# Three up slabs of the last gated block multiplied as fp32, transposes in two banks, two more load slots

**Profiler page.** One profiled execution on the slowest core, in us unless ns is written; L12 is line 12 of the kernel. 1 busy time (PEld: TensorE's weight loads), 2 busy tenths in 40 slices (PEclk: granted clock), 3 DMA queues, 4 the chain that ended last, 5 costly groups with the idle time before them and its releaser, 6 DMA issues.

```text
span 604.2 us, 7972 instructions; the slowest of 8 cores (601.7 to 604.2 us)
## 1 busy us (share of the span) xinstructions
PE 579.8 (96%) x3135; PEld 425.3 (70%) x3135; DVE 482.5 (80%) x523; ACT 410.6 (68%) x484; POOL 5.7 (1%) x13
## 2 busy tenths in 40 slices
PE   8999999999999999999999999999999988888996
PEld 8999999999977756655655455656565575555563
DVE  2778877764369877898987798899679999899895
ACT  4765666643358776767775767767667579799774
POOL 1002000000000000000000000000000000000000
PEclk9999999999999999999999999999999999799999
DMA  8999999965679558999999999999999999999940
GB/s 237 324 291 323 329 326 337 310 221 218 218 239 342 186 192 270 321 328 341 335 338 339 332 326 348 334 335 344 320 327 346 339 337 346 316 335 346 338 170 19
DMA packets 27254, 180.10 MB, mean 298 GB/s; under 512 B 4813, under 2 KB 5135, under 8 KB 5585
## 3 DMA queue, kind: packets, MB, share of 16 engines
q1 hardware_dynamic: 27217, 179.59, 88.8%
HBM read 179.31 MB, written 0.26 MB: 297 GB/s over the span
## 4 chain that ended last, share of the span: by engine, by line
PE 71%; DVE 17%; ACT 8%; DMA 3%; issue 1%; SPq 0%; ACTq 0%; DVEq 0%
DVE w_lo L793 13%; PE bank L1242 13%; PE bank L1244 12%; PE bank L1243 12%; PE bank L1479 11%; ACT w_hi L468 5%; PE bank L1481 5%; PE bank L1431 5%; DMA raw<-weights 3%; PE bank L1433 2%; PE bank L1548 2%; PE bank L1379 2%; PE bank L1251 1%; PE bank L1327 1%; PE bank L1324 1%
## 5 line engine op out<-in xcount | busy, mean ns | idle before, releaser
L793 DVE TENSOR_TENSOR w_lo<-raw,w_hi 128x2048 fp32r<-128x2048 f32 x161 | 364.1, 2286 | 40.4 <-ACT w_hi L468 39.4
L468 ACT ACTIVATE w_hi<-raw 128x2048 fp32r<-128x2048 f32 x161 | 302.8, 1908 | 13.3 <-PE bank L1244 8.9
L1242 PE MATMUL bank<-w_hi,x_parts 128*66 128x512 f32 (+3 forms) x268 | 106.5, 397 | 1.0 <-DVE w_lo L793 0.9
L1479 PE MATMUL bank<-x_parts,w_hi 128*128 128x388 f32 x352 | 103.3, 364 | 0.7 <-DVE w_lo L797 0.5
L1244 PE MATMUL bank<-w_hi,x_parts 128*66 128x512 f32 (+3 forms) x268 | 103.7, 387 | 0.0
L1243 PE MATMUL bank<-w_lo,x_parts 128*66 128x512 f32 (+3 forms) x268 | 103.7, 387 | 0.0
L1481 PE MATMUL bank<-x_parts,w_lo 128*128 128x194 f32 x352 | 89.3, 254 | 0.0
L1479 PEld LDWEIGHTS bank<-x_parts,w_hi 128*128 128x128 f32 x352 | 66.4, 189 | 1.3 <-issue 0.7
L1481 PEld LDWEIGHTS bank<-x_parts,w_lo 128*128 128x128 f32 x352 | 67.3, 191 | 0.0
L1242 PEld LDWEIGHTS bank<-w_hi,x_parts 128*66 128x66 f32 (+1 forms) x268 | 37.5, 140 | 25.2 <-DVE w_lo L793 3.0
L1244 PEld LDWEIGHTS bank<-w_hi,x_parts 128*66 128x66 f32 (+1 forms) x268 | 37.3, 139 | 23.4
(11 more groups left out here) (191 smaller groups left out, 593.4 us busy)
## 6 DMA issues: line engine op xcount, KB each, us to landing
raw<-weights SPq DMA_DIRECT2D x169, 1024.0 KB, 16.8
x<-xT SPq DMA_DIRECT2D x1, 776.0 KB, 5.9
sgu_gain<-sgu_gb SPq DMA_DIRECT2D x1, 512.0 KB
spatial_E<-sgu_wT SPq DMA_DIRECT2D x1, 264.0 KB
outT<-x SPq DMA_DIRECT2D x2, 128.0 KB, 2.0
spatial_M<-sgu_wT SPq DMA_DIRECT2D x1, 136.1 KB
p_raw<-pT SPq DMA_DIRECT2D x1, 132.0 KB
cst<-consts SPq DMA_DIRECT2D x1, 68.0 KB
```

The lines of the kernel that those rows point to most:

```text
L468: nc.scalar.activation(w_hi[:, ring(n), :], raw[SLOT[n]][:, :], ACT.Copy).then_inc(hi_ready, 1)
L793: nc.vector.tensor_tensor(w_lo[SLOT[n]][:, :], raw[SLOT[n]][:, :], w_hi[:, s, :].bitcast(F32), ALU.subtract).then_inc(lo_ready, 1)
L1242: nc.tensor.matmul(out, a_hi, w_hi[:, ring(n), c], start=start, stop=False)
L1479: nc.tensor.matmul(bank[b][:, 0:2 * WIN], w_hi[:, f % RING, c], x_parts[:, k, :, :].rearrange("p s t -> p (s t)"), start=(k == 0), stop=False)
```

**Timings so far.**

| | before |
|---|---|
| time, median of 3 runs | 605.32 us (604.79 to 605.79) |
| profiled execution, time | 606.03 us |
| its span, slowest core | 604.2 us (cores 601.7 to 604.2) |
| TensorE busy | 579.8 us, 96% |
| VectorE busy | 482.5 us, 80% |
| ScalarE busy | 410.6 us, 68% |
| loads | 180.10 MB, mean 298 GB/s |
| `w_lo` splits, VectorE | 161, mean 2286 ns |
| `w_hi` splits, ScalarE | 161, mean 1908 ns |
| small ScalarE steps of a job in the last gated block | 595, 364 and 276 ns |
| small VectorE steps of a job there | 406 and 283 ns |
| one fp32r product in the chain at 518 us, in the stretch with the low clock | 0.43 us |
| load share, 220 to 230 and 230 to 240 us | 0.80 and 0.74 |
| last issue of a slab; load share from 580 us on | 557 us; 0.11 of 24 us |
| last `w_hi` split starts | 592.0 us |

**Reference program.**

```python
def swiglu(x, w_gate, w_up, w_down):
    return (jax.nn.silu(x @ w_gate) * (x @ w_up)) @ w_down

def reference(x, ...):
    for i in range(DEPTH):
        ff1 = swiglu(x, ffn_w_gate[i, 0], ffn_w_up[i, 0], ffn_w_down[i, 0])
        x = layer_norm(ALPHA * x + 0.5 * ff1, ln_g[i, 0], ln_b[i, 0])
        ...   # mix: attention and gating (i = 0) or short convolution (i = 1)
        x = layer_norm(ALPHA * x + mix, ln_g[i, 1], ln_b[i, 1])
        ff2 = swiglu(x, ffn_w_gate[i, 1], ffn_w_up[i, 1], ffn_w_down[i, 1])
        x = layer_norm(ALPHA * x + 0.5 * ff2, ln_g[i, 2], ln_b[i, 2])
        x = x + (p[i] @ ple_w_proj[i]) * jax.nn.sigmoid(x @ ple_w_gate[i])
    return x
```

**Modification.** In jobs 1, 4 and 7 of the last gated block the first up slab is not split. A product with a tile of zeros opens the bank (all 128 rows), and four fp32 products with the unsplit positions add to its upper 64 rows. The positions are kept, from the second norm of layer 0 on, in `late_x` and its parts in `late_parts`, laid over the space of attention tensors; the space of `x` then gives two more slots, in use once the second output slab of layer 0's mixer is done. The transposes of even and odd jobs go to two banks, and each waits for the subtraction of two jobs back. How far ahead the slabs are split is counted in split slabs, four ahead as before. One GpSimd instruction makes the zeros.

```diff
+WHOLE_JOBS = (1, 4, 7)
-GROWN = 3
+GROWN, LATE = 3, 2
...
+    LATE_AT = FIRST["mix_out", 0] + 1
...
     DIRECT = {FIRST["q", 0], FIRST["up", 0, 1], FIRST["ple_gate", 0], FIRST["up", 1, 0], FIRST["conv_in", 1],
-              FIRST["mix_out", 0] + 1}
+              FIRST["mix_out", 0] + 1,
+              *(FIRST["up", 1, 1] + 2 * j for j in WHOLE_JOBS)}
...
+    def ahead(n):
+
+        return SPLIT[min(PARTS[n] + RING, len(SPLIT)) - 1]
...
+        for s in range(LATE):
+            add_slot(x_at + s * 4 * SLAB)
+        late_x = nc.alloc_sbuf_tensor_at("late_x", [P, DT, MAIN], F32, offset=padded(x_at + LATE * 4 * SLAB))
...
+            pool.wait_ge(conv_ready, 2)
+            nc.gpsimd.tensor_tensor(zero_r[:, :], ident, ident, ALU.subtract).then_inc(zero_ready, 1)
...
                 for j in range(FJOBS + 1):
                     if j > 0:
                         copy_low(j - 1)
-                    split_to(n0 + 2 * j + 3)
+                    split_to(ahead(n0 + 2 * j - 1))
                     if j > 0:
                         silu(j - 1)
                     if j > 1:
                         inner_high(j - 2)
-                    split_to(n0 + 2 * j + 4)
+                    split_to(ahead(n0 + 2 * j))
...
+            def whole_x_slab(n, b):
+
+                pe.wait_ge(loaded[SLOT[n]], 16 * SLOT_LOAD[n])
+                pe.wait_ge(hi_ready, PARTS[n + 1])
+                nc.tensor.matmul(bank[b][:, :], zero_r[:, :], w_hi[:, ring(n + 1), 0:HALF], start=True, stop=False)
+                for k in range(PER):
+                    last = nc.tensor.matmul(bank[b][0:OWN, :], cols(x, k, "O"), raw[SLOT[n]][:, k * HALF:(k + 1) * HALF],
+                                            start=False, stop=False)
+                last.then_inc(slab_used, 1)
...
             def packed_ffn(layer, half, refresh):
+                pe.wait_ge(zero_ready, 1)
...
                 def turn_inner(j):
                     pe.wait_ge(inner_ready, count + j + 1)
-                    if j >= 1:
-
-                        pe.wait_ge(inner_lo, count + j)
+                    if j >= 2:
+
+                        pe.wait_ge(inner_lo, count + j - 1)
                     for kk in range(2):
-                        last = turn(bank[TURN_BANK][:, kk * MAIN + HALO:(kk + 1) * MAIN],
+                        last = turn(bank[PACKED_TURN_BANK[j % 2]][:, kk * MAIN + HALO:(kk + 1) * MAIN],
                                     inner[0:OWN, j % 2, kk * P:(kk + 1) * P], OWN)
...
-                    packed_x_slab(n0 + 2 * j, 0, PACKED_UP_BANK[j % 3], refresh if j == 0 else None)
+                    if j in WHOLE_JOBS:
+                        whole_x_slab(n0 + 2 * j, PACKED_UP_BANK[j % 3])
+                    else:
+                        packed_x_slab(n0 + 2 * j, 0, PACKED_UP_BANK[j % 3], refresh if j == 0 else None)
```

More of the change, by code:

```diff
@@ L83, in plan_slabs, with plan_slots @@
     return first, n
-def plan_slots(n_slabs, grown_at):
+def plan_slots(n_slabs, added):
+    free = [(0, s) for s in range(RAW)] + added
     slot, after, load = [], [], []
     for n in range(n_slabs):
[L90 to L97, removed]
+        at, s = min(free)
+        free.remove((at, s))
         load.append(slot.count(s) + 1)
         slot.append(s)
-        after.append(free)
+        after.append(at)
+        free.append((n + 1, s))
     return slot, after, load
@@ L117, in build_program @@
     GROWN_AT = FIRST["down", 0, 0] + FT // 2
-    SLOT, SLOT_AFTER, SLOT_LOAD = plan_slots(N_SLABS, GROWN_AT)
+    LATE_AT = FIRST["mix_out", 0] + 1
+    SLOT, SLOT_AFTER, SLOT_LOAD = plan_slots(N_SLABS, [(GROWN_AT, RAW + s) for s in range(GROWN)] +
+                                             [(LATE_AT, RAW + GROWN + s) for s in range(LATE)])
     DIRECT = {FIRST["q", 0], FIRST["up", 0, 1], FIRST["ple_gate", 0], FIRST["up", 1, 0], FIRST["conv_in", 1],
-              FIRST["mix_out", 0] + 1}
+              FIRST["mix_out", 0] + 1,
+              *(FIRST["up", 1, 1] + 2 * j for j in WHOLE_JOBS)}
     SPLIT = [n for n in range(N_SLABS) if n not in DIRECT]
@@ L157, in build_program @@
             add_slot(place(f"slot{s}", SLAB))
-        x = sb("x", [P, DT, WIN])
-        x_parts = sb("x_parts", [P, DT, 2, WIN], F32R)
+        x_size, late_size = 4 * DT * WIN, 4 * DT * MAIN
+        x_at = place("x_space", 3 * DT * WIN)
+        x = nc.alloc_sbuf_tensor_at("x", [P, DT, WIN], F32, offset=x_at)
+        x_parts = nc.alloc_sbuf_tensor_at("x_parts", [P, DT, 2, WIN], F32R, offset=x_at + x_size)
         x_hi, x_lo = x_parts[:, :, 0, :], x_parts[:, :, 1, :]
@@ L187, in build_program @@
         for by_group in (normed, stats6, stats2, dev, shift):
-            by_group["O"] = by_group["M"]
+            by_group["O"] = by_group["L"] = by_group["M"]
         cst = sb("cst", [P, P + ROT_HALF])
@@ L198, in build_program @@
         nsink = sb("nsink", [P, HEADS])
-        amask = sb("amask", [P, WIN])
-        spatial = {g: sb(f"spatial_{g}", [P, GROUPS, MAIN]) for g in "EM"}
+        spatial_at = {g: place(f"spatial_{g}_space", GROUPS * MAIN) for g in "EM"}
+        spatial = {g: nc.alloc_sbuf_tensor_at(f"spatial_{g}", [P, GROUPS, MAIN], F32, offset=spatial_at[g]) for g in "EM"}
+        zero_r = nc.alloc_sbuf_tensor_at("zero_r", [P, P], F32R, offset=spatial_at["M"])
         smask = {g: normed["E"][:, i * MAIN:(i + 1) * MAIN] for i, g in enumerate("EM")}
@@ L214, in build_program @@
         rot_tmp = sb("rot_tmp", [P, HEADS, ROT])
-        kz = sb("kz", [P, KV, WIN])
         qT = p_raw[:, 0:QT * MAIN].rearrange("p (j t) -> p j t", j=QT)
-        vz = {g: sb(f"vz_{g}", [P, KV, P]) for g in "EM"}
+        kz_at, amask_at = 2 * 4 * KV * P, 2 * 4 * KV * P + padded(4 * KV * WIN)
+        heads_at = place("heads_space", amask_at // 4 + WIN)
+        vz = {g: nc.alloc_sbuf_tensor_at(f"vz_{g}", [P, KV, P], F32, offset=heads_at + i * 4 * KV * P) for i, g in enumerate("EM")}
+        kz = nc.alloc_sbuf_tensor_at("kz", [P, KV, WIN], F32, offset=heads_at + kz_at)
+        amask = nc.alloc_sbuf_tensor_at("amask", [P, WIN], F32, offset=heads_at + amask_at)
+        late_parts = nc.alloc_sbuf_tensor_at("late_parts", [P, DT, 2, MAIN], F32R, offset=heads_at)
+        late_hi, late_lo = late_parts[:, :, 0, :], late_parts[:, :, 1, :]
+        late_pack = late_parts[:, :, :, :].rearrange("p k s t -> p k (s t)")[:, :, 0:2 * OWN]
         probs = sb("probs", [P, KV, QT, WIN])
@@ L239, in build_program @@
         bank = [ctx.enter_context(nc.psum_tensor(f"bank{b}", [P, 512], F32)) for b in range(8)]
-        loaded = [sem(f"loaded{s}") for s in range(RAW + GROWN)]
+        loaded = [sem(f"loaded{s}") for s in range(RAW + GROWN + LATE)]
         hi_ready, lo_ready, slab_used = sem("hi_ready"), sem("lo_ready"), sem("slab_used")
@@ L248, in build_program @@
         const_loaded, mixer_loaded, out_stored = sem("const_loaded"), sem("mixer_loaded"), sem("out_stored")
-        kz_cleared = sem("kz_cleared")
+        kz_cleared, zero_ready = sem("kz_cleared"), sem("zero_ready")
         setup_ready, angle_ready, table_ready = sem("setup_ready"), sem("angle_ready"), sem("table_ready")
@@ L303, in build_program @@
         sig_ready, ple_ready, ple_turned = sem("sig_ready"), sem("ple_ready"), sem("ple_turned")
-        TOK = {"E": EARLY, "M": MAIN, "O": OWN}
-        AT = {"E": 0, "M": EARLY, "O": EARLY + HALO}
+        TOK = {"E": EARLY, "M": MAIN, "L": MAIN, "O": OWN}
+        AT = {"E": 0, "M": EARLY, "L": 0, "O": HALO}
         WIDE_BANKS = ((0, 1), (2, 3))
         UP_BANK, TURN_BANK = (0, 1), 7
-        PACKED_UP_BANK = (0, 1, 2)
-        FIRST_DOWN_BANKS, DOWN_BANKS = {"E": (4, 5), "M": (6, 7)}, {"M": (1, 3), "O": (3, 5)}
-        FIRST_X_BANKS, X_BANKS = {"E": (0, 0, 1), "M": (2, 1, 3)}, {"M": (7, 6, 2), "O": (7, 7, 2)}
+        PACKED_UP_BANK, PACKED_TURN_BANK = (0, 1, 2), (7, 4)
+        FIRST_DOWN_BANKS, DOWN_BANKS = {"E": (4, 5), "M": (6, 7)}, {"M": (1, 3), "L": (1, 3), "O": (3, 5)}
+        FIRST_X_BANKS, X_BANKS = {"E": (0, 0, 1), "M": (2, 1, 3)}, {"M": (7, 6, 2), "L": (7, 6, 2), "O": (7, 7, 2)}
         ADDED_BANKS = (7, 2)
@@ L316, in build_program @@
         ROWS_BANK, ROWS_AT = 3, HALF - GROUPS
-        PLE_GROUP = ("M", "O")
+        PLE_GROUP = ("L", "O")
         Q_BANK, SU_BANK, KV_BANKS, SV_BANKS = 6, 7, {"E": 4, "M": 2}, {"E": 5, "M": 3}
@@ L353, in build_program, with kept @@
         PIECE = SLAB // HEAD
+        def kept(buf, g):
+            late = {id(x): late_x, id(x_hi): late_hi, id(x_lo): late_lo}
+            return late[id(buf)] if g in "LO" else buf
         def cols(buf, k, g):
-            return buf[:, k, AT[g]:AT[g] + TOK[g]]
+            return kept(buf, g)[:, k, AT[g]:AT[g] + TOK[g]]
         def quad(buf, h, g):
-            return buf[:, h * PER:(h + 1) * PER, AT[g]:AT[g] + TOK[g]]
-        def high_cols(g):
-            return slice(AT[g], AT[g] + TOK[g]) if g != "O" else slice(0, OWN)
+            return kept(buf, g)[:, h * PER:(h + 1) * PER, AT[g]:AT[g] + TOK[g]]
```

(71 more changed lines are left out.)

**After the run.** Change in run time: -0.61%.

The changed kernel is faster: ratio 0.9939 to the kernel before, 95% interval [0.9919, 0.9959], that is 605.31 x 0.9939 = 601.6 us. The profiled execution took 601.21 us, its slowest core a span of 599.4 us (604.2 before). Five of the seven executions of the changed kernel fell into a slower state, in which one die shows a lower granted clock, and on one chip every execution did so, of the kernel before too, nearly always on the second die alone, so that the numbers from that chip are spans of the first die (cores 0 to 3), given as the median over all their executions.

The account below looks back on a forecast made before the run. The splitting engines, ScalarE and VectorE, were taken to bound the last gated block at 5.10 us a job. 605.3 - 6.6 (three saved splits) + 1.0 (jobs where TensorE becomes the limit) = 599.7 us, range 597.0 to 602.7.

Parts of the forecast that it names:

- the splits that were to bring 5.6 us net: Last gated block: three jobs each lose one split, sparing VectorE 6.6 us and ScalarE 5.7 us, both on the path.
- the bank that was to bring little: Last gated block: a second transpose bank removes the loop holding jobs at 5.1 us; alone it brings little, engines being full.
- both splitting engines were full at 5.1 us a job: Last gated block, 522 to 563 us: summed work a job is 5.06 us on ScalarE and 5.1 on VectorE, against 5.10.
- The clock that I named and did not count: Clock 0.81 at 505 to 520 us, possible win uncounted; falling longer or elsewhere it costs 7.6 us, 607.3; slower 0.04.
- less 1.0: Last gated block: 1 us taken off the gain for jobs where TensorE (4.3 us) becomes the limit, VectorE needing 4.5.
- TensorE's price of an fp32 slab: Last gated block: four fp32 products at 0.43 plus a zero product of 0.24, 1.96 us against 1.92 for a split slab.
- the loads free of waits, with 9 us in reserve: After 240 us nobody waits for a load; the last slab is split some 9 us after the loads end.
- The slots alone give nothing: Two slots fill load time idle around 220 to 240 us and protect the load reserve; no time by themselves.

**Why the prediction held in its range, and which steps failed.**

The forecast was faster, 599.7 us in 597.0 to 602.7; measured were 601.6 us. The direction and the range held, but by luck: the splits that were to bring 5.6 us net brought nothing, and the bank that was to bring little brought the whole gain.

**The main cause is the second transpose bank.** With two banks alone, without the fp32 slabs and the slots, the kernel took 602.3 us against 606.4 (ratio 0.9933); with the whole change, beside it, 602.2. With the slots alone it took 606.1, and with the fp32 slabs and the slots but one bank it took as long as before (605.1 against 605.0 us, spans of four cores). I had said that the second bank alone would bring little, since both splitting engines were full at 5.1 us a job. This is the step that failed. The 5.10 us was the loop itself: transposes, high part, low part, the small subtraction that frees the bank, transposes again. With two banks VectorE alone sets the pace, and its job takes 4.93 us. I had added durations (2 x 2.2 + 0.41 + 0.28 = 5.1), but those of successive instructions overlap: from start to start the small steps take 0.33 and 0.20 us, not 0.41 and 0.28. In the same way ScalarE's job takes 4.5 us where I had added up 5.06 (its rows with banks alone, 516.13 to 520.63 us). So in the loop VectorE had 0.17 us a job to spare and ScalarE 0.6. And I looked at the steady jobs only: the second pair of transposes waited behind a full queue of splits, 7.23 us after the first, against 4.73 with two banks. The two together are 2.5 + 8 x 0.17 = 3.9 us, and the stretch from the block's first split to the norm fell from 82.8 to 78.9 us on cores that neither a load nor the clock disturbed.

The Trainium skill, on the page "Perfetto Trace Analysis" (section "Optimizing Tensor Performance", Matmuls), says that independent matmul groups should rotate through different PSUM banks, so that reading out one overlaps the next group's products. By that page the trace agrees, here for transposes: TensorE's 8.3 us of waits for the subtraction are gone with two banks (2.6 us for the gate product, their input, are left).

**The clock that I named and did not count gave some cores more.** In the kernel before, TensorE stood 2.6 us for its second pair of transposes, and on four of the eight cores the granted clock then fell to 0.83 or 0.91 over 505 to 525 us; with the slots alone it did so on six. On the slowest core before, a product took 0.43 us there and the stretch to the norm 84.9 us instead of 82.8. In the two profiled executions of the changed kernel and in the one with banks alone, no core's clock was below 1.00 over that stretch. This is at most 2.1 us of a core's time in the block, beside the 3.9 of the loop. No kernel separates it from the bank; that the wait causes the fall is not shown, as other cores had the same wait and kept 1.00.

**Three saved splits were to bring 6.6 us less 1.0; they bring nothing that was measured.** The stretch from the block's first split to the norm takes 79.0 us with the whole change and 78.9 us with banks and slots but no fp32 slab. The mis-sized term is TensorE's price of an fp32 slab. I read "3.44 us for eight" as eight products; it was four, each of two instructions. An fp32 product of 512 columns costs 0.86 to 0.90 us, not 0.43, so the slab takes 3.58 + 0.23 = 3.81 us, not 1.96, where a split slab takes some 1.9. Three jobs with one fp32 slab then take 15.1 us on TensorE (516.45 to 531.57 us), against 3 x 4.93 = 14.8 us with no fp32 slab. VectorE is spared 6.6 us, but ScalarE, which makes its high parts in program order, stands behind the long slabs for the bank's lower rows (4.7 us), and VectorE stands 6.3 us for those high parts. With half of the fp32 products left out, near the price that I had assumed, its wait fell to 2.8 us, the stretch to the norm to 75.1 us on cores that waited for no load, and the spans of four cores from the 600.2 us of banks and slots to 596.9. So at that price the three slabs would have brought 3.3 to 3.8 us, not 5.6, and at the measured one they bring nothing.

The Trainium skill, "FP8 and Floating Point Precision" (section "TensorE Precision Notes"), says that a true fp32 product is four passes through the array. By that page a product costs four times one pass, and the trace nearly agrees: 3.58 / 4 = 0.90 us against 0.23, 3.8 to 3.9 times.

**I called the loads free of waits, with 9 us in reserve; that was wrong.** I judged the reserve by the last slab, but the one that matters is two beyond the last down slab, since ScalarE splits it before it copies the sums for the norm. On three of eight cores the block before ended in it, after a wait of 0.9 us on core 0 (it landed at 577.4 us). The slots alone give nothing (606.1 against 606.4 us, ratio 0.9998), as I had said. But without them the faster block runs into the loads. On one chip the change without slots took 603.3 us, and banks and slots without fp32 slabs took 600.2; the stretch to the norm was 80.5 to 82.1 us against 78.9. On another chip banks alone lost 0 to 1.4 us of it to loads (78.9 to 80.3 us). I had expected that taking the slots away would change nothing, and then that the banks would be worth at most 1.5 us without them; both were wrong. Why the loads cost more in the first case is open: that run was on another chip, it had the fp32 slabs, and its cores reached the block 1 to 5 us later.

What also stays open: on one chip, in one alternation, banks and slots without the fp32 slabs were not set beside the whole change. That the fp32 slabs are worth nothing rests on the duration from the block's first split to the norm (78.9 and 79.0 us) and on banks alone against the whole change (602.3 and 602.2 us), where the slots' small part is included.

**What to carry to other kernels.**

A repeating chain that runs through a buffer's release is a loop, and has a period of its own: compare it with each engine's work per period, counted from start to start of its instructions and not by adding durations that overlap, and look at the first turns of the loop too. Count the products that the source writes, not the instructions of a row, before taking a price from it. And find which load is needed first in program order, not which lands last.

**What was not expected of the hardware.**

An fp32 product of 512 columns took 0.86 us (8 instructions in 3.44 us, before) to 0.90 us (8 in 3.58 us, after), against 0.23 for one fp32r pass: nearly four times, while each single row of it (592 ns) looks only half again as long as a pass (392 ns). The granted clock fell after the same wait of 2.6 us on some cores and not on others (four of eight before, six of eight with the slots alone). And a load can look late that is not: slab 165 landed at 573.7 us with banks alone (core 0) and at 577.5 us on another chip with the fp32 slabs and without the slots (core 1), but counted from the block's first split that is 77.7 and 77.9 us; on the three other cores there it was 78.6 to 79.5.
